# Hybrid attention encoder on eight cores: the norms of tiles 4 to 7 moved from the end of mixer A to the beginning of the MLP behind it

## What was changed

Tiles 4 to 7 are put on the list of held norms, too. At the beginning of the MLP behind a mixer A one of them is started with each piece of up product, until all four are out. In the first quarter of token group 0 in the MLPs behind a mixer A, the pieces come in another order: slices 0 to 5 of tokens 0 to 511, slices 0 to 5 of tokens 512 to 1023, then slices 6 and 7 of either. Before, the two blocks took turns: slice 0 of the first block, slice 0 of the second, slice 1 of the first, and so on.

```diff
@@ -312,8 +312,10 @@
         order.put(item, 2 * mm_ns(512))
         if item[2] == 3 and item[4] == 1:
             t = item[3]
-            if t < 8:
+            if t < 4:
                 order.normalise(("M", self.li, 0), t)
+            elif t < 8:
+                order.hold.append((("M", self.li, 0), t))
             else:
                 order.hold.append((("M", self.li, 1), t))
 
@@ -483,17 +485,22 @@
             elif li < 3:
                 order.put(("EB", li + 1))
         for fq in range(4):
-            for fcc in range(8):
-                for m, (m0, m1) in enumerate(MOV[tg]):
-                    if fq == 0 and fcc == 0:
-                        for t in range(m0 // 128, (m1 + 127) // 128):
-                            order.need(("NT", ("M", li, tg), t))
-                    order.put(("up", li, tg, fq, fcc, m), 8 * mm_ns(m1 - m0))
-                    pieces += 1
-                    if order.rest:
-                        order.rest.rest()
-                    if order.hold and pieces % 4 == 0:
-                        order.normalise(*order.hold.pop(0))
+            wide = [(fcc, m) for fcc in range(8) for m in range(len(MOV[tg]))]
+            if li % 2 == 0 and (tg, fq) == (0, 0):
+                wide.sort(key=lambda x: (x[0] // 6, x[1]))
+            for fcc, m in wide:
+                m0, m1 = MOV[tg][m]
+                if order.hold and order.hold[0][0] == ("M", li, 0):
+                    order.normalise(*order.hold.pop(0))
+                if fq == 0 and fcc == 0:
+                    for t in range(m0 // 128, (m1 + 127) // 128):
+                        order.need(("NT", ("M", li, tg), t))
+                order.put(("up", li, tg, fq, fcc, m), 8 * mm_ns(m1 - m0))
+                pieces += 1
+                if order.rest:
+                    order.rest.rest()
+                if order.hold and pieces % 4 == 0:
+                    order.normalise(*order.hold.pop(0))
             for t in TG[tg]:
                 order.put(("dn", li, tg, fq, t), 16 * mm_ns(512))
                 if fq == 3:
```

## What the kernel has to compute

```python
def rms_norm(x, g):
    xf = x.astype(jnp.float32)
    y = xf * lax.rsqrt(jnp.mean(xf * xf, axis=-1, keepdims=True) + EPS)
    return (y * g.astype(jnp.float32)).astype(x.dtype)

def diff_out(o, subln_g, w_o, lam_init):
    B, S = o.shape[:2]
    o = rms_norm(o, subln_g) * (1.0 - lam_init)
    return o.reshape(B, S, A_V) @ w_o

def sq_relu_mlp(h, w_up, w_down):
    return jnp.square(jax.nn.relu(h @ w_up)) @ w_down

# in run_trunk, for each layer i:
        x = x + o
        x = x + sq_relu_mlp(rms_norm(x, norm_mlp_g[i]), mlp_w_up[i], mlp_w_down[i])
```

## The kernel as it stood

| what | before |
|---|---|
| device time, median of 3 | 3383.86 us |
| lowest, highest of 3 | 3382.03, 3946.01 us |
| the profiled execution's own time | 3385.39 us |
| its span, slowest of 8 cores | 3384.3 us (cores 3367.2 to 3384.3) |
| granted TensorE clock, cores | 0.994 to 0.997 |
| TensorE (PE) busy | 3239.1 us, 96% |
| VectorE (DVE) busy | 1770.4 us, 52% |
| ScalarE (ACT) busy | 1460.0 us, 43% |
| GpSimd (POOL) busy | 787.7 us, 23% |
| first up product of the MLP behind mixer A, layer 0 | 578.75 us |
| the same, layer 2 | 2239.48 us |

### Profiler output for the unedited kernel

How to read it: one execution, slowest core, us unless ns; L and a number is a source line. 1 busy time by engine, 2 the same in 40 slices (tenths; PEclk the granted TensorE clock), 3 DMA queues, 4 the chain that set the end, 5 groups by cost and what they waited for, 6 DMA issues and landing times.

```text
span 3384.3 us, 73836 instructions; the slowest of 8 cores (3367.2 to 3384.3 us)
## 1 busy us (share of the span) xinstructions
PE 3239.1 (96%) x24434; PEld 1765.3 (52%) x24434; DVE 1770.4 (52%) x3409; ACT 1460.0 (43%) x2786; POOL 787.7 (23%) x1392
## 2 busy tenths in 40 slices
PE   6999997999998999999999999889999989999999
PEld 4666764444444544444457666544444445444444
DVE  6456556535346674353354655664444466534444
ACT  4666667213125761131247666652221267412212
POOL 2555543111110001111135555521011100010110
PEclk9999999999999999999999999999999999999999
DMA  6956554868365337484576466447675542755653
GB/s 154 115 82 90 82 82 64 94 74 115 54 91 78 45 56 106 63 118 55 87 104 100 77 85 94 72 72 85 91 94 79 75 62 39 99 74 91 109 77 91
DMA packets 565387, 285.52 MB, mean 84 GB/s; under 512 B 304378, under 2 KB 522468, under 8 KB 565028
## 3 DMA queue, kind: packets, MB, share of 16 engines
q0 software_dynamic: 275648, 173.24, 41.5%
q1 hardware_dynamic: 289380, 107.57, 17.2%
HBM read 360.10 MB, written 43.78 MB: 119 GB/s over the span
## 4 chain that ended last, share of the span: by engine, by line
PE 85%; issue 4%; DVE 3%; DMA 3%; ACT 3%; SPq 0%; POOL 0%; DVEq 0%; ACTq 0%; POOLq 0%
PE ps L1406 26%; PE ps L1373 25%; PE ps L1161 6%; PE ps L1206 6%; PE ps L1131 4%; PE ps L1356 3%; PE ps L1336 3%; PE ps L1178 3%; PE ps L1241 3%; DMA RING<-mlp_w_down 2%; PE ps L1287 2%; ACT ARENA L1511 1%; PE ps L1265 1%; DVE ARENA L1707 1%; PE ps L1389 1%
## 5 line engine op out<-in xcount | busy, mean ns | idle before, releaser
L1373 PE MATMUL ps<-HT,RING 128*128 128x512 bf16 (+1 forms) x5120 | 921.9, 342 | 0.4 <-issue 0.4
L1579 DVE TENSOR_TENSOR X<-ps,X 128x512 f32<-128x512 f32 x832 | 569.1, 689 | 641.3 <-PE ps L1406 464.8
L1406 PE MATMUL ps<-RING,ARENA 128*128 128x512 bf16 x4096 | 890.5, 379 | 5.0 <-DMA RING<-mlp_w_down 5.0
L1568 ACT ACTIVATE ARENA<-ps 128x512 f32<-128x512 f32 (+1 forms) x640 | 320.6, 522 | 1253.7 <-PE ps L1373 1242.7
L1373 PEld LDWEIGHTS ps<-HT,RING 128*128 128x128 bf16 x5120 | 431.4, 98 | 489.9 <-issue 6.7
L1406 PEld LDWEIGHTS ps<-RING,ARENA 128*128 128x128 bf16 x4096 | 399.4, 98 | 486.0 <-issue 8.5
L1847 DVE TENSOR_TENSOR ARENA<-ARENA 128x512 bf16<-128x512 f32 (+1 forms) x640 | 371.8, 598 | 524.6 <-ACT ARENA L1568 524.5
L1511 ACT ACTIVATE ARENA<-ps 128x1024 bf16<-128x1024 f32 (+2 forms) x608 | 554.5, 961 | 139.8 <-PE ps L1131 138.4
L1867 POOL DMA_DIRECT2D RING<-mlp_w_up x128 | 112.8, 883 | 1282.5 <-PE ps L1406 432.8
L1161 PE MATMUL ps<-ARENA 128*128 128x129 bf16 x4640 | 331.8, 221 | 20.5 <-DVE ARENA L1707 12.4
L1161 PEld LDWEIGHTS ps<-ARENA 128*128 128x128 bf16 x4640 | 290.5, 99 | 75.5 <-issue 43.1
(11 more groups left out here) (119 smaller groups left out, 2574.0 us busy)
## 6 DMA issues: line engine op xcount, KB each, us to landing
RING<-mlp_w_up POOLq DMA_DIRECT2D x128, 512.0 KB, 9.8
RING<-mlp_w_down POOLq DMA_DIRECT2D x128, 512.0 KB, 14.6
a_k_prompt<-ARENA SPq DMA_DIRECT2D x128, 128.0 KB, 2.1
a_v_prompt<-ARENA SPq DMA_DIRECT2D x128, 128.0 KB, 2.6
RING<-a_w_qkv POOLq DMA_DIRECT2D x48, 256.0 KB, 8.1
RING<-b_w_qkv POOLq DMA_DIRECT2D x18, 512.0 KB, 7.6
X<-x_prompt SPq DMA_DIRECT2D x16, 512.0 KB, 9.0
y_prompt<-ARENA SPq DMA_DIRECT2D x16, 512.0 KB, 2.6
```

Source lines behind the costliest of these rows:

```text
L1373: m = pe.matmul(PS[bank][:, 0:m1 - m0], ring_w(w, 256)[:, c, (fcc % 2) * 128:(fcc % 2) * 128 + 128], hT_ap(c, m0, m1), start=(c == 0), sto ...
L1406: m = pe.matmul(PS[bank][0:R, :], AT_ap(fcc, lc, lc + R), ring_o(w, fcc % 2, dh), start=(fcc == 0), stop=(fcc == 7))
L1568: act.activation(out=rel_ap(relus % 3, m1 - m0), in_=PS[BANK[it]][:, 0:m1 - m0], func=AF.Relu).then_inc(a_relu.sem, a_relu.up(it[1:]))
L1579: return dve.tensor_tensor(X[0:R, t, dh * 512:dh * 512 + 512], PS[bank][0:R, :], X[0:R, t, dh * 512:dh * 512 + 512], ALU.add)
```

## A guess before measuring

VectorE and ScalarE, not TensorE, were taken to set the pace in mixer A's tail. From 3383.9 us, -8 for the tail and +12 for the stall gave 3388; forecast 3387 us, range 3375 to 3397.

## Timing with the edit

The kernel needs nearly the same time, 0.49% more.

The changed kernel is slower by half a per cent: ratio 1.0049, 95% interval 1.0036 to 1.0062. All ratios and comparisons in this document use executions in which no die ran slow; in the profile of the kernel with eight slices first cores 0 to 3 did, so that its medians are those of cores 4 to 7. On the 3383.86 us of before the ratio makes 3400.4 us, 16.6 us more (12 to 21 by the interval). The profiled execution took 3401.57 us.

What follows compares the result with a forecast made beforehand.

Steps and rivals of the forecast that it cites:

- The gain in the tail of mixer A: Last turns of mixer A: taking four norms off VectorE and ScalarE gains 4 us per passage, 8 us in all.
- The wait for tile 7: Start of the MLP: the seventh piece starts at 17 to 19 us, so TensorE stalls 5 to 7 us per passage.
- the price of the wait: MLP behind mixer A: the loss counted is the stall itself, 5 to 7 us per passage, 12 us in all.
- the ring costs nothing: Weight ring in the MLP: slots released a few pieces later, next weights needed only in the down products; cost nothing.
- The sum: Whole kernel: 3383.9 - 8 + 12 = 3388 us, a small loss.

Runs made afterwards that it cites:

- the kernel with eight slices first: As the changed kernel, but all 8 slices of the first 512 tokens run before the second 512; ratio 1.0033 to the kernel before (3395 us).

## Review

### Why the prediction was too low

**The main cause.** The four norms cost less time where they were than the wait that they cause where they are now. Taken out of mixer A's tail they give back 3.6 us per passage. Moved into the MLP they end too late: TensorE reaches the first piece of tokens 512 to 1023 and waits 6.4 us for the transpose of tile 7, then runs all or most of its next 8 matmuls at half clock (granted clock 0.50), and the stretch from the first up to the first down product takes 40.6 and 41.0 us instead of 31.1. The kernel takes 3400.4 us instead of 3383.9 (ratio 1.0049). With the order of the pieces changed and the norms left in mixer A that stretch stays at 31.1 us and the ratio is 1.0007 (0.9989 to 1.0025): the moved norms make the loss, not the order. With the pieces as changed and only the scaling and the transpose of the tiles placed earlier in the engines' lists the wait falls to 4.0 and 4.5 us; with the norms moved and the pieces in the old order it is 12.3 us.

**The gain in the tail of mixer A.** Predicted: VectorE and ScalarE bind there, and without four norms TensorE gains 4 us per passage. Measured: 39.7 us become 36.1, 3.6 us. Right in size, and it is the moved norms that bring it: with the order of the pieces changed alone the tail stays at 39.7 us. That it is less than the 5 us of work taken off either engine would fit a chain of exponentials, masks and value products in the last turns that the norms do not touch; no run tests this, nor which of the two engines it was that held TensorE up.

**The wait for tile 7.** Predicted: 5 to 7 us, because scalings, activations and sums stand in one queue on VectorE, with tile 7's scaling ending near 14 us behind the MLP's beginning. Measured: the beginning is at 571.85 us and the scaling ends at 587.45, 15.6 us behind it; the seventh piece starts 19.4 us behind it, where 17 to 19 were forecast; the wait is 6.4 us, and 1.0 us more goes to a sum that waits for VectorE. The path was right, and the wait lies in the range. ScalarE had tile 7's square ready at 582.45 us; the 3.7 us from there to the start of the scaling are VectorE's queue. The transpose took 3.3 us from issue to the start of the piece that needs it, near the 3 us that the prediction gave for a free queue and below its 4.9.

**What failed: the price of the wait.** The prediction set the loss equal to the wait. After 6.4 us without a matmul TensorE's granted clock is 0.50 for about 4 us on core 5: the piece behind the wait takes 3.57 us instead of 1.89 (3.24 to 3.57 over the cores), and on three cores the piece after it 2.51 to 2.59. So from first up to first down product 9.5 and 9.9 us are lost where 6 were forecast. By medians of the cores 6.5 us are the wait, 1.0 and 1.1 the sum's wait for VectorE, and 2.1 and 2.3 the slow stretch behind the wait.

**What failed: "the ring costs nothing".** The prediction said that the slots of the weight ring come free a few pieces later and that this costs nothing, as the next weights are needed only in the down products. It did not count that the loads are then pressed together. Before, the three loads of down weights are issued 23.5, 14.8 and 7.9 us ahead of the first down product (core 5); in the changed kernel 14.8, 10.5 and 7.9 us. The third, for which TensorE then waits, is issued no later than before, but it takes 11.3 us to land where it took 8.4. With the order of the pieces changed alone it takes 11.7 us, and with the norms moved and the old order 8.6. So it is the new order that lengthens it, by putting the loads close behind one another; what in the transfers makes them slower was not tested. The first block of down products takes 2.2 and 0.6 us more.

**The sum.** Predicted: -8 for the tail and +12 for the stall, 3388 us by the sum and 3387 as forecast, with a range to 3397. Measured: -7.2, +19.4 between first up and first down product, +2.8 in the down products: +15.0 in the two passages, and 16.6 by the clock of the whole kernel. The direction and "within 2%" held; the loss was mis-sized by the two terms above. What the remaining 1.6 us are was not traced.

**What was not tried.** No kernel had the scaling early and the loads of weights left where they were, with more than six slots in the ring. Whether the move can win anything in that form stays open.

### What to carry to other kernels

Work moved from behind one bottleneck to the start of the next stage is worth its gain only if its last result is there when the next stage asks for it: add up the queue of each engine that it passes (square, scaling among the stage's own work, transpose), not its own duration. Price a wait of several microseconds at TensorE above its length, by the slower pieces behind it (2.1 to 2.3 us here, behind 6.5). And when the order of a loop is turned to hide a latency, look at which buffers it holds longer: running eight slices ahead instead of six took away the wait for tile 7 entirely, and 7.6 of the 12.3 us so won went to loads that were issued closer together and landed too late.

### What was not expected of the hardware

How little idling can lower the clock. Behind the waits of 4.0, 6.4 and 12.3 us the granted clock is 0.50, but it also falls in the kernel before, behind shorter ones. Core 5 of that kernel, in mixer B of layer 1, behind a wait of 1.19 us (L1336 is a projection of 8 matmuls):

```profile
1063.59 0.40 PE L1265 MATMUL ps<-ARENA 64*128 64x256 bf16 x6 [1.19 <-ACT ARENA L1540]
1063.92 3.35 PE L1336 MATMUL ps<-HT,RING 128*128 128x512 bf16 x8
...
1068.28 1.90 PE L1336 MATMUL ps<-HT,RING 128*128 128x512 bf16 x8
```

The granted clock is 0.50 from 1064.2 to 1067.6 us, and 8 matmuls of one line take 3.35 us there and 1.90 behind it. Yet at 544.80 us of the same core a wait of 1.28 us leaves no slow matmul behind. So the length of the last wait alone does not tell whether the clock falls.

Nor does the price follow the length of the wait: behind 4.0 and 6.4 us the next piece takes the same 3.57 us on core 5, and what is lost beyond the waits, from the first up to the first down product, is 2.1 to 2.8 us in the medians for waits of 4.0, 4.5, 6.5 and 12.3 us. Behind a wait of 3.64 us, in the kernel with eight slices first, 8 matmuls took 2.32 us instead of 1.89. How long the slow stretch lasts differs from core to core under the same wait: on core 5 of the changed kernel one slow piece, on cores 2, 4 and 7 also a second one of 2.5 to 2.6 us.
